# Second block: values, queries, keys and gate by seven products of quarter blocks

**Trace summary.** One profiled execution on the slowest core, in us unless ns is written; L12 is line 12 of the kernel. 1 busy time (PEld: TensorE's weight loads), 2 busy tenths in 40 slices (PEclk: granted clock), 3 DMA queues, 4 the chain that ended last, 5 costly groups with the idle time before them and its releaser, 6 DMA issues.

```text
span 3198.6 us, 47003 instructions
## 1 busy us (share of the span) xinstructions
PE 3127.8 (98%) x20687; PEld 2766.9 (87%) x20698; DVE 1744.8 (55%) x2691; ACT 339.4 (11%) x644; POOL 60.5 (2%) x116
## 2 busy tenths in 40 slices
PE   6899999999999999999999999999999999999998
PEld 3588854478889999999999999989988898899998
DVE  1039855412216577766666677763211164996665
ACT  1010000013230000011110000001002101100010
POOL 0000000020000000000000000000000000000000
PEclk9899998999999999999999999999999999999999
DMA  8888865774445555755555555555355554554443
GB/s 303 289 263 267 270 214 185 262 184 119 125 125 158 170 162 171 181 160 171 171 159 167 164 171 170 162 144 145 107 145 134 144 170 132 146 145 119 119 144 120
DMA packets 656599, 548.01 MB, mean 171 GB/s; under 512 B 23909, under 2 KB 619456, under 8 KB 647693
## 3 DMA queue, kind: packets, MB, share of 16 engines
q1 hardware_dynamic: 628224, 467.69, 49.1%
q0 software_dynamic: 10832, 70.41, 6.0%
q10 hardware_dynamic: 17341, 6.90, 0.9%
HBM read 542.75 MB, written 2.22 MB: 170 GB/s over the span
## 4 chain that ended last, share of the span: by engine, by line
PE 94%; DMA 4%; DVE 2%; issue 0%; ACT 0%; ACTq 0%; SPq 0%; DVEq 0%; POOLq 0%
PE psum L451 39%; PE psum L483 13%; PE psum L472 9%; PE psum L544 5%; PE psum L608 3%; DMA arena<-w_mod 2%; PE psum L851 2%; PE psum L850 2%; PE psum L844 2%; PE psum L510 2%; PE psum L841 2%; PE psum L839 2%; PE psum L849 2%; PE psum L836 2%; PE psum L721 1%; PE psum L503 1%
## 5 line engine op out<-in xcount | busy, mean ns | idle before, releaser
L451 PE MATMUL psum<-arena,ring 128*128 128x256 f32 (+2 forms) x5632 | 1298.5, 391 | 7.9 <-DVE arena L2089 7.2
L451 PEld LDWEIGHTS psum<-arena,ring 128*128 128x128 f32 x5632 | 1066.5, 191 | 221.1 <-issue 84.5
L483 PE MATMUL psum<-arena 128*128 128x128 f32 x3584 | 409.5, 275 | 0.3 <-DVE arena L1693 0.3
L483 PEld LDWEIGHTS psum<-arena 128*128 128x128 f32 x3584 | 404.7, 192 | 0.5 <-DVE arena L1693 0.5
L472 PE MATMUL psum<-arena,ring 128*128 128x128 f32 x2688 | 309.4, 275 | 0.0
L472 PEld LDWEIGHTS psum<-arena,ring 128*128 128x128 f32 x2688 | 305.0, 192 | 0.3
L1681 DVE TENSOR_TENSOR arena<-ring 128x2048 f32<-128x2048 f32 x56 | 128.3, 2292 | 187.8 <-PE psum L483 187.7
L1821 DVE SCALAR_TENSOR_TENSOR arena<-arena,cvec 128x2048 f32<-128x2048 f32 x60 | 141.0, 2350 | 78.8 <-DMA arena<-w_mod 77.5
L544 PE MATMUL psum<-ring,arena 128*128 128x128 f32 x1536 | 173.2, 275 | 0.0
L544 PEld LDWEIGHTS psum<-ring,arena 128*128 128x128 f32 x1536 | 172.5, 192 | 0.5 <-issue 0.4
L1662 DVE TENSOR_TENSOR arena<-arena 128x512 f32<-128x512 f32 (+6 forms) x248 | 122.7, 495 | 15.6 <-DVE arena L2546 5.8
(11 more groups left out here) (315 smaller groups left out, 3014.3 us busy)
## 6 DMA issues: line engine op xcount, KB each, us to landing
ring<-w_ff SPq DMA_DIRECT2D x128, 1024.0 KB, 5.9
ring<-w_in SPq DMA_DIRECT2D x104, 1024.0 KB, 6.4
arena<-w_mod POOLq DMA_DIRECT2D x64, 1024.0 KB, 6.7
ring<-ab_w_in SPq DMA_DIRECT2D x56, 1024.0 KB, 5.6
ring<-cd_w_in SPq DMA_DIRECT2D x48, 1024.0 KB, 5.8
ring<-w_mod SPq DMA_DIRECT2D x32, 1024.0 KB, 8.1
ring<-w_o SPq DMA_DIRECT2D x16, 1024.0 KB, 5.7
ring<-ab_w_out SPq DMA_DIRECT2D x16, 1024.0 KB, 5.7
```

Source lines behind the costliest of these rows:

```text
L451: mm = pe.matmul(psum[:, s, m * N:(m + 1) * N], w[:, k, m * P:(m + 1) * P], x(k)[:, 0:N], start=(j == 0), stop=(j == kt - 1))
L483: mm = pe.matmul(o, tb[:, i, j, :], x(t, j), start=(j == 0), stop=(j == HT - 1))
```

**Starting point.**

| what | us |
|---|---|
| median of 3 runs (lowest, highest) | 3202.68 (3200.07, 3205.72) |
| the profiled execution: its own time | 3200.63 |
| its span | 3198.6 |
| TensorE busy in the span | 3127.8 (98%) |
| VectorE busy in the span | 1744.8 (55%) |
| the stretch of vb, va, qa, ka and gate, by the chain (its end 27.6 us, four unpaired blocks, ahead of the first pair after it) | 2184.1 to 2556.8 |

**Computes.**

```python
def ab_layer(h, w_in, gla_w_gate, gla_b_gate, gla_norm_g, w_out):
    B, S, _ = h.shape
    z = h @ w_in
    qa, ka, va, qb, kb, vb, g_low, gate = jnp.split(z, AB_SPLIT, axis=-1)
    sh_a = (B, S, DSW_HEADS, DSW_HEAD_DIM)
    ya = dilated_attention(qa.reshape(sh_a), ka.reshape(sh_a), va.reshape(sh_a)).reshape(B, S, DSW_WIDTH)
    log_a = jax.nn.log_sigmoid(g_low @ gla_w_gate + gla_b_gate) / GLA_TAU
    sh_k = (B, S, GLA_HEADS, GLA_DK)
    ob = chunked_gated_linear_attention((qb * GLA_DK ** -0.5).reshape(sh_k), kb.reshape(sh_k),
                                        vb.reshape(B, S, GLA_HEADS, GLA_DV), log_a.reshape(sh_k))
    yb = head_rmsnorm(ob, gla_norm_g)
    y = jnp.concatenate([ya, yb], axis=-1) * jax.nn.silu(gate)
    return y @ w_out
```

**Patch.** The 48 slots of vb, va, qa, ka and gate become 24 pairs by `pair`. For vb and va (the first 8 pairs) the operands change places, so that tokens stay in the rows (`tokens`). The small matmuls move inside a pair, ahead of its last four products (`within_ab`), or behind it (`behind_ab`). VectorE's `levels` is cut into four parts behind the first four pairs, the softmax of the dilated attention is cut in two around the differences of the next pair's weights, the scaling of heads is cut into four. ScalarE takes the added pairs from SBUF instead of PSUM (`taken`, one semaphore `ab_taken` for all). The weight differences (TX) lie where the residual was and the sums of inputs (SH) where tables of the later state-space layer were; both regions of 2 MB are copied to device memory before, and back after the last pair. Core of the diff:

```diff
+        TX, SH = at(0, 4, HT, P), [at(36080 + 1024 * i, HT, P) for i in range(4)]
...
-            def pair(p, x, tb, mid=None, first=0):
...
+                def product(o, w, z, **kw):
+
+                    return pe.matmul(o, z, w, **kw) if tokens else pe.matmul(o, w, z, **kw)
...
                 for o, f, m, t in ((psum[:, a, 0:P], 0, 0, 0), (psum[:, a, P:2 * P], 1, 0, 1),
                                    (psum[:, b, 3 * P:4 * P], 1, 1, 6)):
                     for j in range(HT):
-                        mm = pe.matmul(o, quarters(s0 + j // 4, f, m)[:, j % 4], x(t, j), start=(j == 0),
-                                       stop=(j == HT - 1))
+                        mm = product(o, quarters(s0 + j // 4, f, m)[:, j % 4], x(t, j), start=(j == 0),
+                                     stop=(j == HT - 1))
...
-                        mm = pe.matmul(o, tb[:, i, j, :], x(t, j), start=(j == 0), stop=(j == HT - 1))
+                        mm = product(o, tb[:, i, j, :], x(t, j), start=(j == 0), stop=(j == HT - 1))
...
+            def within_ab(i):
+
+                if i == 5:
+                    pe.wait_ge(sem("levels_ready"), n["levels_ready"].next())
+                if 5 <= i < 13:
+                    level_scores(GLA, (i - 5) // 2, (i - 5) % 2)
+                elif i == 13:
+                    head_sums(GLA["SQ"], 0, 2)
+                if 15 <= i < 23:
+                    dil_values(i - 15)
+                if 14 <= i < 22:
+                    dil_scores(i - 14)
+
+            def behind_ab(i):
+                if i == 6:
+                    pe.wait_ge(sem("ab_taken"), 4)
+                if i in (6, 8, 10, 12):
+                    head_values(GLA, (i - 6) // 2, 2)
+                if 14 <= i < 22:
+                    dil_turn(i - 14)
 
             def low_rank():
                 n["load_glw"].n += 2
@@ -1001,15 +1002,15 @@
                     low_rank()
                 elif q == 5:
                     decays()
-            beside_tokens("vb", H2, "act", alone)
-            beside_tokens("va", H2, "act", beside_ab(0))
-            beside("qa", H2, "act", beside_ab(8))
-            beside("ka", H2, "act", beside_ab(16))
-            beside("gate_ab", H2, "act", beside_ab(24))
+
+            pe.wait_ge(sem("input_sums"), n["input_sums"].next())
+            for i in range(24):
+                pair(i, halves(H2, SH), TX, mid=lambda i=i: within_ab(i), tokens=i < 8)
+                behind_ab(i)
...
             def last_gated(k):
-                if k == 0 or k == KT - 1:
-                    n["gated"].n = KT - 1 if k == 0 else KT
+                if k in (0, KT - 2):
+                    n["gated"].n = KT - 2 if k == 0 else KT
                     pe.wait_ge(sem("gated"), n["gated"].now())
...
+            pool.wait_ge(sem("tables_made"), n["tables_made"].next())
+            pool.dma_start(kept[1], at(36080, 4096)).then_inc(sem("load_tables_out"), 16)
+            pool.wait_ge(sem("residual_made"), n["residual_made"].next())
+            pool.dma_start(kept[0], at(0, 4096)).then_inc(sem("load_residual_out"), 16)
+            pool.wait_ge(sem("load_tables_out"), 16)
+            pool.wait_ge(sem("load_residual_out"), 16)
+            pool.wait_ge(sem("sums_left"), n["sums_left"].next())
+            pool.dma_start(at(0, 4096), kept[0]).then_inc(sem("load_kept_residual"), 16)
+            pool.dma_start(at(36080, 4096), kept[1]).then_inc(sem("load_kept_tables"), 16)
...
+            v.sem_inc(sem("residual_made"), n["residual_made"].up())
+            v.wait_ge(sem("load_tables_out"), 16)
+            quarter_sums(H2, SH, "input_sums")
...
+            v.wait_ge(sem("load_residual_out"), 16)
+            w = pair_differences("vb", 0, TX)
+            pair_sums(0, w, TX)
...
+            gate_at = {17: (0, 1), 18: (2, 3), 19: (4,), 20: (5,), 21: (6, 8, 9), 22: (7, 10, 11), 23: (12, 13)}
+            for i in range(24):
+                if 5 <= i < 13:
+                    mask_scores(GLA, (i - 5) // 2, (i - 5) % 2)
+                elif i == 13:
                     head_var(GLA["SQ"][:, 0:4, :], 2 * P)
-                    head_scale(Y[:, HT:KT, :], GLA["SQ"][:, 0:4, :], 2, "gla_norm_g_2", 0)
-                if 18 <= t <= 34 and t % 2 == 0:
-                    if t > 18:
-                        take_values(Y, (t - 20) // 2, 1)
-                    if t < 34:
-                        dil_soften((t - 18) // 2)
-                if t in gate_at:
-                    gate_tile(gate_at[t])
-                if t >= 32:
-                    gate_tile(t - 24)
+                if 15 <= i < 23:
+                    take_values(Y, i - 15, 1)
+                if 14 <= i < 22:
+                    dil_max(i - 14)
+                if i < 23:
+                    w = pair_differences("vb", i + 1, TX)
+                if 14 <= i < 22:
+                    dil_soften(i - 14)
+                if i < 23:
+                    pair_sums(i + 1, w, TX)
+                if i >= 2:
+                    v.wait_ge(sem("ab_taken"), i - 1)
+                pairs_added(i)
+                v.sem_inc(sem("pair_ready"), n["pair_ready"].up())
+                if i < 4:
+                    levels(GLA, 0, 2 * i + 1, 2 * i + 2)
+                elif i in (6, 8, 10, 12):
+                    take_values(Y[:, HT:KT, :], (i - 6) // 2, 2)
+                    if i == 12:
+                        head_squares(GLA["SQ"], Y[:, HT:KT, :])
+                elif 14 <= i < 18:
+                    head_scaled(i - 14)
+                for k in gate_at.get(i, ()):
+                    gate_tile(k)
+            fast[0] += 24
+
+            v.sem_inc(sem("sums_left"), n["sums_left"].up())
+            gate_tile(14)
+            gate_tile(15)
...
+            v.wait_ge(sem("load_kept_residual"), 16)
```

More of the change, by code:

```diff
@@ L183, in program @@
         bias_rows = nc.dram_tensor("bias_rows", (NHEAD, DRS, PADW), F32).ap()
+        kept = nc.dram_tensor("kept", (2, P, 4096), F32).ap()
         def at(off, *shape):
@@ L286, in program @@
                                                                               for l in range(4)],
-               "SC": at(12288, 2, 3, P), "SQ": at(28800, HT, T)}
+               "SC": at(24576, 2, 3, P), "SQ": at(28800, HT, T)}
         SU5 = at(8192, HT, T)
@@ L460, in quarters, with pair @@
                 return ring[:, s, :].rearrange("p (i f m c) -> p i f m c", f=2, m=2, c=P)[:, :, f, m]
-            def pair(p, x, tb, mid=None, first=0):
+            def pair(p, x, tb, mid=None, first=0, tokens=False):
                 a, b, s0 = 2 * (p % 2), 2 * (p % 2) + 1, 2 * (p % 2)
@@ L928, in dil_scores @@
             def dil_scores(i):
[L929 to L934, removed]
+                pe.wait_ge(sem("ab_taken"), 13 + i // 2)
                 b = 4 + i % 2
@@ L952, in dil_values @@
                     sem(full("dve", 7)), n[full("dve", 7)].up())
[L954 to L966, removed]
-                    if 18 <= t <= 34 and t % 2 == 0:
-                        if t > 18:
-                            dil_values((t - 20) // 2)
-                        if t < 34:
[L971 to L974, removed]
+            def within_ab(i):
[16 more added lines that the diff above has]
+                    dil_turn(i - 14)
             def low_rank():
@@ L1023, in s5_inputs @@
                     pe.wait_ge(sem("s5_tables"), n["s5_tables"].next())
+                    pe.wait_ge(sem("load_kept_tables"), 16)
                 c = "dve" if ut < 4 else "act"
@@ L1423, in _ @@
             settled("qkb_ready")
-            beside("vb", tokens(VB), alone)
-            settled("vb_ready")
             def dil_exps(i):
@@ L1436, in dil_turned, with taken @@
                 A(PTD, psum[:, 6, 0:384], ACT.Copy).then_inc(sem(free("act", 6)), n[free("act", 6)].up())
[L1438 to L1457, removed]
+            def taken(i):
+                act.wait_ge(sem("pair_ready"), n["pair_ready"].next())
+                for m in range(2):
+                    z, k = STAGE[:, 4 * (i % 2) + 2 * m:4 * (i % 2) + 2 * m + 2, :], 2 * (i % 4) + m
+                    tile = lambda y, k: y[:, k, :].rearrange("p (a t) -> p a t", a=2)
+                    if i < 8:
+                        ins = A((VB, VA)[i // 4][:, :, k * P:(k + 1) * P], z, ACT.Copy)
+                    elif i < 12:
+                        ins = A(tile(QA, k), z, ACT.Copy, scale=float(P) ** -0.5)
+                    elif i < 16:
+                        ins = A(tile(KA, k), z, ACT.Copy)
+                    else:
+                        ins = A(tile(GATE2, 2 * (i - 16) + m), z, ACT.Silu)
+                ins.then_inc(sem("ab_taken"), n["ab_taken"].up())
+            for i in range(24):
+                if i == 13:
+                    root(GLA["SQ"][:, 0:4, :])
+                if 14 <= i < 22:
+                    dil_exps(i - 14)
+                    dil_turned(i - 14)
+                taken(i)
             root()
@@ L2341, in tables @@
                     s5_ct(p // 17)
```

(59 more changed lines are left out.)

**Estimate beforehand.** The prediction took TensorE to bound the stretch from the second block's values to its gate. Its terms, 3202.7 - 35.3 (products removed) + 2.5 (wait at the end) + 1 (transposes), gave about 3171 us, range 3165 to 3184 us.

**Outcome.** New time over old: 0.9885, so faster.

| | before | after |
|---|---|---|
| median, us (lowest to highest, 4 runs each) | 3204.2 (3200.07 to 3208.7) | 3166.48 (3164.0 to 3174.87) |
| span of the profiled execution | 3198.6 | 3173.1 |
| stretch from the first block of vb to the first output block | 372.6 | 340.4 |
| from the first pair of the output projection to the end | 614.2 | 614.3 |

The ratio of the times is 0.9885, 95% interval 0.9866 to 0.9905, that is 30 to 43 us less. The forecast was 3171 us in a range of 3165 to 3184 us.

A forecast was written before the change was run, and what follows sets the result against it.

The forecast's parts named there:

- TensorE sets the pace of the stretch, and the gain is the product left out: Second block's values to gate: TensorE bounds it; eight pairs save 1.8 us each, sixteen 1.3 us each, 35 us in all.
- VectorE fits in: In the 24 pairs: VectorE's 11 to 12 us of work a pair fit in pairs of 12.5 to 14.3 us.
- The allowance of 1 us: Attention part: transposes after a pair wait for the softmax, which VectorE finishes just in time; 1 us allowed in all.
- The end of the stretch: Gate tiles 12 and 13 are multiplied only behind the last recombination, so TensorE newly waits about 2.5 us.
- The copies of residual and tables to memory and back cost nothing: Copies to memory, 2 MB each, run while TensorE multiplies; the residual returns during 27.6 us of unpaired output blocks.
- The estimate for the residual's way back: After the last pair: the residual's return takes some 14 us, estimated from 6.7 us for 1 MB.
- The way to end slower: Inside each of 24 pairs TensorE, VectorE and ScalarE wait for each other, 1.8 us lost; about 3214 us; chance of slower 0.04.

**Why the prediction was right.**

The kernel got faster because TensorE, which sets the pace of the stretch from the values to the gate, does seven products where it did eight: the stretch fell from 372.6 to 340.4 us. The forecast's steps one by one:

**TensorE sets the pace of the stretch, and the gain is the product left out: right, and the main cause.** The forecast: eight pairs save 1.8 us each and sixteen save 1.3 us each, 35 us in all. The traces: 335.4 us of projections before (16 blocks at 7.15, 32 at 6.91), 24 x 12.51 = 300.1 us after, 35.3 us less. That these microseconds are TensorE's own was shown by doing one product twice in every pair: the stretch grew from 340.4 to 383.3 us, by 42.9 us, exactly 24 products of 1.79 us, and the kernel became slower than before (3215.7 for 3201.2 us). So nothing but the eighth product that is left out pays for the change. With eight products the stretch is 10.7 us longer than before: 7.6 us because 32 of the 48 blocks are now in the narrower form (14.29 for 13.82 us a pair), and 3.1 us of the waits told of below.

The 256-column matmuls of before are part of the sum: a record of 128 columns takes 111.7 ns (12.51 us / 112), one of 256 columns 215.8 ns (62.16 us / 288 before), less than twice as much. So seven products in place of eight save only 9.5% against the wide form (12.51 for 13.82 us) and the full 12.5% against the narrow one (12.51 for 14.29 us). The Trainium skill, page "TensorE: Matmul & The Clock Gate", section "Wait — 56ns, not 53.3ns?", states a fixed 2.5 ns on top of N / 2.4 for each warm matmul; if a record is two such passes (an assumption that no run tests), that gives estimates of 111.7 ns for 128 columns, as the trace has it, and of 218.3 ns for 256, where the trace has 215.8 and decides.

**VectorE fits in: right, with a little less work than forecast.** Forecast 11 to 12 us of work in a pair; measured 10.5 us in the attention pairs of 14.2 us and 10.1 us in the first four of 12.5 us. The work that counts is the one ahead of the transposes, in which TensorE turns the softmax's result. The forecast called it just in time and allowed 1 us. In the trace the softmax ended at 2416.82 us for transposes at 2416.88 us, and one pair of eight was 0.2 us late; with 0.17 us more for that pair's transposes, as TensorE had stood, and 0.05 us more for those of each of eight pairs (0.38 for 0.33 us before) that is 0.8 us. The allowance of 1 us was a guess at lateness; half of what was measured is not lateness but the transposes taking longer, which the forecast did not consider. With 1.22 us more of VectorE's work ahead of the softmax's end the stretch took 350.5 us, with the same work behind it 340.1 us.

**The end of the stretch: right, 2.5 us forecast, 2.2 us measured.** Gate tiles 12 and 13 are multiplied behind the last recombination; TensorE's only long wait in the stretch, 2.2 us, is released by that multiplication (L2657). The sum of the terms, -35.3 + 2.2 + 0.8 = -32.3 us, is what the two traces show (-32.2); the forecast's own sum was -35.3 + 2.5 + 1 = -31.8 us.

**The copies of residual and tables to memory and back cost nothing: right.** The estimate for the residual's way back was 14 us from 6.7 us for 1 MB; 2 MB landed in 10.5 us (median of the two). VectorE waited 2.2 us for it at the first output block, and TensorE did not: the output blocks after the stretch took 27.86 us with the copies and without. With all copies left out the stretch was 340.6 us and the kernel 3166.97 us.

**The way to end slower did not come about.** The forecast's strongest way to a slower kernel was that TensorE, VectorE and ScalarE wait for each other inside every pair, 1.8 us in each of 24. TensorE's list of waits shows 0.2 us inside one pair, and nothing inside the others. The mechanism exists, though: 1.22 us of work in the wrong place brought it out in all eight attention pairs, 10.1 us together.

**What stays open.** The medians fell by 37.7 us, the stretch by 32.2 us. The interval of the timed difference, 30 to 43 us, holds both. Within the traces nothing else differs but the opening, the work ahead of the stretch, and a fall of the clock told of at the end: the stretch began at 2184.1 us in the kernel before and between 2178.8 and 2190.6 us in the five executions with pairs. Four of these five are of kernels that are the same up to there (2178.8, 2184.4, 2184.6 and 2190.6 us), so this is scatter. TensorE's granted clock differed there: over the first 180 us it was 0.95 in the two executions with the shortest openings (2178.8 and 2179.8 us), 0.93 in that of the kernel before, and 0.91 in the other three. The kernel without copies, whose stretch was shorter by 32.0 us, fell by 34.2 us in its medians. So I take the 5 us for scatter; with one trace of the kernel before that isn't shown, and a part of it could belong to the change. That the median of 3166.5 us lies inside the forecast's range, 1.5 us above its lower end, is luck in part: single executions of the kernel after took 3164.0 to 3174.9 us. The forecast for the stretch, 31.8 us less where 32.2 us were measured, owes nothing to this scatter.

**What to carry to other kernels.**

Price a cut in the number of products by the records of the form that it replaces: against wide matmuls part of the saving is lost, as two narrow ones took longer than one wide one (9.5% saved here in place of 12.5%). When another engine gets more work beside a busy TensorE, its sum must fit, but its order decides: look for the one result that TensorE takes next, and put every optional operation behind it. A buffer that is missing on chip can be had by sending 2 MB away and back, if the way back ends in a stretch in which its reader has time: here VectorE waited 2.2 us for it, off TensorE's path.

**What the runs showed of the hardware.**

A wait of TensorE of about 2.2 us was sometimes followed by a fall of its clock. The six traces have eleven such waits, one in the kernel before and two in each of the others; behind two of them the clock fell. Windows (length; busy us (instructions) of PE, PEld, DVE, ACT, POOL; granted clock; DMA share; GB/s) of the kernel with the eighth product, the wait at the stretch's end and the time behind it (the granted clock is the third column from the end):

```profile
2565.70:2567.90 2.20, 0.00 (x0) 0.02 (x1) 1.93 (x6) 0.93 (x3) 0.24 (x1) 1.00 0.88 222
2567.90:2575.00 7.10, 7.09 (x25) 6.03 (x26) 5.65 (x7) 1.07 (x1) 0.82 (x2) 0.76 0.89 330
```

and of the kernel in which VectorE does 1.22 us more behind the softmax in eight pairs, at the next place where TensorE stands, ahead of the second layer:

```profile
2621.70:2624.00 2.30, 0.05 (x2) 0.04 (x1) 1.98 (x6) 0.00 (x0) 0.00 (x0) 1.00 0.81 202
2624.00:2632.80 8.80, 8.80 (x33) 7.52 (x34) 2.14 (x6) 0.00 (x0) 0.00 (x0) 0.81 0.01 3
```

A mean clock of 0.76 or 0.81 there is a mixture of the two levels, 1.2 and 2.4 GHz. Each time it cost 1.7 us (29.55 for 27.86 us of output blocks; 8.83 for 7.14 us of one block). The kernel after had the same two waits, and its granted clock behind both was 1.00; the second:

```profile
2633.90:2636.10 2.20, 0.00 (x1) 0.03 (x1) 1.97 (x6) 0.00 (x0) 0.00 (x0) 1.00 0.75 190
2636.10:2643.20 7.10, 7.10 (x33) 6.27 (x34) 2.14 (x6) 0.00 (x0) 0.00 (x0) 1.00 0.01 4
```

So a wait of 2.2 us costs 2.2 us in some executions and 3.9 us in others, which the forecast's 2.5 us for the wait at the end of the stretch did not consider. By the Trainium skill, page "TensorE: Matmul & The Clock Gate", section "What's actually happening", the clock is gated by how busy TensorE has been of late and has these two levels; the rows agree in that both of these falls came right behind a wait, and show besides that the same wait need not bring one. Why it did in two of eleven stays open.
